# Attention's h rows made on GpSimd, the last two tiles' experts chosen together, and two shorter phase ends

**Trace summary.** The page is one execution under the profiler, slowest core; times in us unless marked ns, Lnnn a source line. Parts: engine busy times, 40 slices in busy tenths (PEclk is TensorE's granted clock), DMA queues, the critical chain, the costliest instruction groups (busy, mean ns, idle before and its releaser), DMA issues. The chain is left out here.

```text
span 3211.0 us, 56110 instructions
## 1 busy us (share of the span) xinstructions
PE 2834.3 (88%) x22975; PEld 1863.2 (58%) x22975; DVE 1447.4 (45%) x2929; ACT 769.0 (24%) x1478; POOL 407.2 (13%) x650
## 2 busy tenths in 40 slices
PE   7999999888776799998867666999999999999999
PEld 3556755544443345766433333488888776588843
DVE  3665768321111443656111112877754553355551
ACT  1224751122111322640111111421113231211100
POOL 0000220333332000120322221100000100100000
PEclk8999999999998899999988888999999999999999
DMA  8933033999999652035999998312221122323237
GB/s 328 355 113 110 1 134 131 386 416 427 426 426 426 245 131 85 7 139 212 387 426 428 426 426 350 133 65 88 79 105 53 54 77 84 88 79 105 105 135 270
DMA packets 190086, 679.43 MB, mean 212 GB/s; under 512 B 52766, under 2 KB 94222, under 8 KB 165830
## 3 DMA queue, kind: packets, MB, share of 16 engines
q1 hardware_dynamic: 178174, 655.56, 52.4%
q0 software_dynamic: 11616, 21.03, 1.7%
q10 hardware_dynamic: 104, 0.10, 0.0%
HBM read 653.37 MB, written 33.98 MB: 214 GB/s over the span
## 5 line engine op out<-in xcount | busy, mean ns | idle before, releaser
L2365 DVE TENSOR_TENSOR na_bias<-na_bias,pH 128x128 f32<-128x128 f32 x54 | 15.6, 288 | 386.2 <-ACT na_bias L2350 386.2
L2365 DVE TENSOR_TENSOR room<-room,pH 128x128 f32<-128x128 f32 x64 | 18.5, 289 | 377.2 <-ACT room L2350 377.2
L2330 PE MATMUL pH<-room 128*32 128x256 f32 x1856 | 112.3, 397 | 25.3 <-DMA room<-in_moe_w 25.3
L2330 PE MATMUL pH<-w,na_bias 128*32 128x256 f32 x1472 | 94.9, 416 | 39.6 <-DMA w<-in_moe_w 39.6
L2330 PE MATMUL pH<-room,na_bias 128*32 128x256 f32 x1472 | 96.2, 420 | 37.8 <-DMA room<-in_moe_w 37.8
L1583 PE MATMUL pT<-ident,early 128*128 128x128 f32 x672 | 112.2, 286 | 14.1 <-ACT early L1713 4.2
L1549 PE MATMUL pS<-room 64*128 64x256 f32 (+1 forms) x816 | 107.9, 393 | 7.5 <-ACT early L1702 4.1
L2330 PE MATMUL pH<-w,room 128*32 128x256 f32 x1728 | 104.5, 397 | 10.3 <-DMA w<-in_moe_w 10.3
L2330 PEld LDWEIGHTS pH<-room 128*32 128x32 f32 x1856 | 62.0, 115 | 70.8 <-issue 34.1
L1583 PEld LDWEIGHTS pT<-ident,early 128*128 128x128 f32 x672 | 73.2, 142 | 47.9 <-issue 27.0
L2330 PEld LDWEIGHTS pH<-w,na_bias 128*32 128x32 f32 x1472 | 50.9, 120 | 81.1 <-issue 56.1
(11 more groups left out here) (750 smaller groups left out, 5960.6 us busy)
## 6 DMA issues: line engine op xcount, KB each, us to landing
w<-in_moe_w SPq DMA_DIRECT2D x92, 2048.0 KB, 51.8
room<-in_moe_w SPq DMA_DIRECT2D x48, 2048.0 KB
early<-in_moe_w SPq DMA_DIRECT2D x32, 2048.0 KB
mw<-in_mod_w SPq DMA_DIRECT2D x24, 2048.0 KB, 10.4
ring<-in_w_ff_down SPq DMA_DIRECT2D x33, 1024.0 KB, 4.8
ring<-in_w_in SPq DMA_DIRECT2D x15, 2048.0 KB, 7.9
turned_rows<-in_moe_w SPq DMA_DIRECT2D x8, 2048.0 KB
na_bias<-in_moe_w SPq DMA_DIRECT2D x8, 2048.0 KB
```

The lines of the kernel that those rows point to most:

```text
L2330: last = pe.matmul(pH[strip(s), 0:2 * P].rearrange("p (j n) -> p j n", j=2), xT[:, k, :], slot_of(g, "w13", b)[:, :, k, s * P:(s + 1) * P] ...
L2365: dve.tensor_tensor(hh[:], hs[:], pH[:, P:2 * P], ALU.mult).then_inc(gated, 1)
```

**Starting point.**

- time, median of 3 runs: 3214.45 us (3212.08 to 3218.81)
- profiled execution, time: 3213.11 us
- its span: 3211.0 us
- TensorE busy: 2834.3 us, 88%
- VectorE busy: 1447.4 us, 45%
- ScalarE busy: 769.0 us, 24%
- GpSimd busy: 407.2 us, 13%
- mean granted TensorE clock: 0.964
- HBM over the span: 214 GB/s

**Task.**

```python
h = layer_norm(ALPHA * h + gate * (attention @ w_out), g, b)       # h_mid; f = modulate(h)
g_logits = f @ w_group + b_group                                   # 4 groups
g_idx = top_k(g_logits, 1)
e_logits = (f @ w_router + b_router)[group g_idx]                  # 8 of 32 experts
top_v, top_i = top_k(e_logits, 2)                                  # two experts per token
...
h = layer_norm(ALPHA * h_mid + gate * sum_of_two_experts, g, b)    # combine, with the norm rows g and b
...
q, k, v = (rms_norm(h) @ w_in)                                     # dilated attention's q, k (rotated) and v
```

**Change tried.** The h rows are made by GpSimd, by half rows, from the same normalised r, and VectorE waits for them before it overwrites r. The second last tile's choice of experts is left out of its place between the two halves of the last tile; its logits alone are taken there, and both tiles are chosen together at the end (`choose_two`). TensorE's filler products at the end go from 27 to 18. The norm rows are loaded after the first tile instead of the second. The last unit of the rope phase signals its products one by one, its P3 goes to another bank, and its outputs are written directly into `dv`. The diff, with declarations left out:

```diff
+
+            for n in range(total):
+                for half in range(2):
+                    x = columns(half)
+                    pool.wait_ge(n_ready, 2 * n + half + 1)
+                    step(pool.tensor_tensor(h[:, n % 2, x], r[:, x], lrow[:, 0, x], ALU.mult))
+                    pool.tensor_tensor(h[:, n % 2, x], h[:, n % 2, x], lrow[:, 1, x], ALU.add).then_inc(h_ready, 1)
...
                 dve.wait_ge(mixed, 2 * n + half + 1)
+                if n:
+                    dve.wait_ge(h_ready, 2 * (n - 1) + half + 1)
                 dve.tensor_tensor(r[:, x], pS[n % 2][:, x], mrow[:, v, 0, x], ALU.mult).then_inc(x_used, 1)
...
+            def take_logits(n):
+                dve.wait_ge(routed, n + 1)
+                dve.tensor_tensor(logits[:, n, :], pO[:, 36 * n:36 * n + 36], rb[:], ALU.add).then_inc(logged, 1)
+
+            def choose_two(a):
+
+                tiles, x, both_tmp, oh = slice(a, a + 2), gates.x, gates.tmp, gates.oh
+
+                def top(at, n_src):
+                    return gates.m[:, tiles, at:at + 1].broadcast_to([P, 2, n_src])
+
+                def first_max(src, n_src, m_at, out, compare):
+
+                    tmp = both_tmp[:, :, 0:n_src]
+                    down = gates.down[:, 0:n_src].rearrange("p (o n) -> p o n", o=1).broadcast_to([P, 2, n_src])
+                    step(dve.tensor_reduce(gates.m[:, tiles, m_at:m_at + 1], src, AX.X, ALU.max))
+                    step(dve.tensor_tensor(tmp, src, top(m_at, n_src), ALU.is_equal))
+                    step(dve.tensor_tensor(tmp, tmp, down, ALU.mult))
+                    step(dve.tensor_reduce(gates.m[:, tiles, 8:9], tmp, AX.X, ALU.max))
+                    step(dve.tensor_tensor(out, tmp, top(8, n_src), compare))
+
+                dve.wait_ge(logged, a + 2)
+                other = both_tmp[:, :, NG:2 * NG]
+                first_max(logits[:, tiles, 0:NG], NG, 0, other, ALU.not_equal)
+                for n in range(2):
+                    last = dve.scalar_tensor_tensor(out=x[:, n].rearrange("p (a b) -> p a b", a=NG),
+                                                    in0=other[:, n].rearrange("p (a o) -> p a o", o=1).broadcast_to([P, NG, EPG]), scalar=NEG,
+                                                    in1=logits[:, a + n, NG:36].rearrange("p (a b) -> p a b", a=NG), op0=ALU.mult, op1=ALU.add)
+                step(last)
+                first_max(x, NE, 1, oh[:, 0, tiles], ALU.is_equal)
+                step(dve.scalar_tensor_tensor(out=x, in0=oh[:, 0, tiles], scalar=-1e38, in1=x, op0=ALU.mult, op1=ALU.add))
+                first_max(x, NE, 2, oh[:, 1, tiles], ALU.is_equal)
+                step(dve.tensor_tensor(gates.both[:, tiles], oh[:, 0, tiles], oh[:, 1, tiles], ALU.add))
+                for n in (a, a + 1):
+                    step(dve.tensor_tensor(gates.upto[:, n + 1], gates.upto[:, n], gates.both[:, n], ALU.add))
+
...
-                m, tmp, x, oh = gates.m[:, n], gates.tmp, gates.x, gates.oh
+                m, tmp, x, oh = gates.m[:, n], gates.tmp[:, 0], gates.x[:, 0], gates.oh
...
                 if n == total - 1:
-                    choose(n - 1)
+                    take_logits(n - 1)
                 add_rows(n, 1)
...
                     dve.tensor_tensor(f[:, x], f[:, x], mrow[:, v, 1, x], ALU.add).then_inc(f_ready, 1)
-                step(dve.tensor_tensor(h[:, n % 2], r[:], lrow[:, 0], ALU.mult))
-                dve.tensor_tensor(h[:, n % 2], h[:, n % 2], lrow[:, 1], ALU.add).then_inc(h_ready, 1)
                 if 0 < n < total - 1:
                     choose(n - 1)
-            choose(total - 1)
+            take_logits(total - 1)
+            choose_two(total - 2)
...
                     sp.dma_start(gate[:], g["mods"][l, 0:1, 5 * D:6 * D].broadcast_to([P, D])).then_inc(gate_in, 16)
-                if t == 1:
+                if t == 0:
                     for i, x in enumerate((g["ln_g"], g["ln_b"])):
...
                     of_w, of_x = factors[name]
+                    to = banks[0][:, 0:HT] if last_unit(q, b) and name == "P3" else place_of(b, name)
                     for k in range(C // 2):
                         at_w, at_x = (of_w[:, k, unit], of_x[:, k]) if q < NQK else (of_x[:, k, unit], of_w[:, k])
-                        last = pe.matmul(place_of(b, name), at_w, at_x, start=(k == 0), stop=(k == C // 2 - 1))
+                        last = pe.matmul(to, at_w, at_x, start=(k == 0), stop=(k == C // 2 - 1))
                 return last
...
                     pe.wait_ge(s_made, q + 2 if q else b + 1)
-                    products(q, b, ("P6", "P7", "P5", "P4", "P3")).then_inc(raised[b], 1)
+                    if last_unit(q, b):
+                        products(q, b, ("P6", "P7", "P5")).then_inc(raised[b], 1)
+                        products(q, b, ("P4",)).then_inc(fourth, 1)
+                        pe.wait_ge(posted[0], q + 1)
+                        products(q, b, ("P3",)).then_inc(third, 1)
+                    else:
+                        products(q, b, ("P6", "P7", "P5", "P4", "P3")).then_inc(raised[b], 1)
...
                     act.activation(Z[:, 6 + b], place_of(b, "P1"), ACT.Copy).then_inc(taken[b], 1)
+                    if last_unit(q, b):
+                        act.wait_ge(outer_made, 1)
+                        act.activation(dv[:, b, q - NQK, 0:HN], Z[:, 1], ACT.Copy)
+                        act.activation(dv[:, b + 2, q - NQK, HN:2 * HN], Z[:, 4], ACT.Copy)
+                        continue
                     act.wait_ge(posted[b], q + 1)
...
                 step(dve.tensor_tensor(Z[:, 5], Z[:, 0], place_of(b, "P7"), ALU.add))
+                if last_unit(q, b):
+                    dve.tensor_tensor(Z[:, 0:5:4], Z[:, 0:6:5], twice(place_of(b, "P5"), HT), ALU.add).then_inc(outer_made, 1)
+                    dve.wait_ge(outer_made, 1)
+                    dve.wait_ge(fourth, 1)
+                    dve.tensor_tensor(dv[:, b, q - NQK, HN:2 * HN], Z[:, 5], place_of(b, "P4"), ALU.add)
+                    dve.wait_ge(third, 1)
+                    dve.tensor_tensor(dv[:, b + 2, q - NQK, 0:HN], Z[:, 0], banks[0][:, 0:HT], ALU.add)
+                    return
                 step(dve.tensor_tensor(Z[:, 0:5:4], Z[:, 0:6:5], twice(place_of(b, "P5"), HT), ALU.add))
...
```

More of the change, by code:

```diff
@@ L1464, in _ @@
                 sp.dma_start(g["f"][tile(n), :], f[:]).then_inc(f_stored, 16)
-                sp.wait_ge(h_ready, n + 1)
+                sp.wait_ge(h_ready, 2 * (n + 1))
                 sp.dma_start(g["h_mid"][tile(n), :], h[:, n % 2]).then_inc(h_stored, 16)
@@ L1910, in choose @@
                     dve.wait_ge(prepared, 1)
-                dve.wait_ge(routed, n + 1)
-                dve.tensor_tensor(logits[:, n, :], pO[:, 36 * n:36 * n + 36], rb[:], ALU.add).then_inc(logged, 1)
+                take_logits(n)
                 dve.wait_ge(logged, n + 1)
@@ L1971 @@
 PIECE = 2
-BUSY = {"rows": 27, "half": 5, "gates": 17, "listed": 3, "begun": 4, "slots": 9, "table": 3, "rows_in": 26, "units": 3, "sums": 16, "tile": 12}
+BUSY = {"rows": 18, "half": 5, "gates": 17, "listed": 3, "begun": 4, "slots": 9, "table": 3, "rows_in": 26, "units": 3, "sums": 16, "tile": 12}
 W13, W2 = 2 * C * DE, DE // P * D
@@ L2005, in __init__ @@
         self.token, self.row1, self.strip = self.take(NTILE), self.take(2 * nt), self.take(1)
-        self.down, self.x, self.tmp, self.og = self.take(NE), self.take(NE), self.take(NE), self.take(NG)
+        self.down, self.x, self.tmp, self.og = self.take(NE), self.take(2, NE), self.take(2, NE), self.take(NG)
         self.oh, self.both, self.upto = self.take(2, nt, NE), self.take(nt, NE), self.take(nt + 1, NE)
@@ L3210, in rope_phase @@
         raised, taken, posted = (ph.sems(k) for k in ("raised", "taken", "posted"))
-        x_ready, x_used, s_made, order, mask_in = (ph.sem(n) for n in ("x_ready", "x_used", "s_made", "order", "mask_in"))
+        x_ready, x_used, s_made, order, mask_in, fourth, third, outer_made = (
+            ph.sem(n) for n in ("x_ready", "x_used", "s_made", "order", "mask_in", "fourth", "third", "outer_made"))
         block = ph.block()
@@ L3218, in weights, with last_unit @@
             return ring[:, (ROPE_JOB + q) % RING]
+        def last_unit(q, b):
+            return q == NQK + NV - 1 and b == 1
         def place_of(b, name):
@@ L3232, in _ @@
                 sp.wait_ge(raised[1], j - 1 - ROPE_JOB)
+                if j == GATE_JOB + 1:
+                    sp.wait_ge(third, 1)
                 load_weights(sp, g, j)
```

**After the run.** Change in run time: +0.19%.

The changed kernel takes 3220.58 us (median of 22 runs), the kernel before 3214.91 us in as many runs: a ratio of 1.0019, 95% interval 1.0012 to 1.0025. It is slower, by 5.7 us.

The account below looks back on a forecast made before the run. TensorE was taken to bound the attention tails, with shifts passing whole into weight streaming. Terms: +11 +2.8 -2.3 -3.6 = +7.9 us, put at +5 in case alternation bites less often: 3219 us, range 3204 to 3227.

Parts of the forecast that it names:

- the attention tails: Attention phase, tail over token tiles: TensorE bounds it, so taking h's two operations from VectorE shortens nothing by itself.
- the f chain: VectorE's operations making f per tile: four h operations fall on it, three delay f's second half, 3.5 us.
- One hold-up: Attention tails: a half-row h operation on GpSimd delays a VectorE operation with two SBUF inputs by 1.2 us.
- the slack of 1.8 us: Layer 0 tail: VectorE finishes f's second half 1.8 us before TensorE turns it, leaving 1.7 us waiting per tile.
- The last tile of each layer: End of each layer: 3.2 us gained, 3.5 lost to alternation, 1.1 to the joint choice; 1.4 lost per layer.
- The rope phase's end: Last unit of the rope phase: copies and sums shrink to one sum of 0.6 us, gaining 3.6 us.
- The norm rows' 2.3 us: Later phases: the wait of 2.62 us for the norm rows nearly vanishes, gaining 2.3 us.
- the combine phase's gain: The 2.3 us expected from the norm rows' wait nearly vanishing.
- the alternation: GpSimd's tensor_tensor and VectorE's two-SBUF-input operations exclude each other; biting less often was why +5 replaced +7.9.
- the strongest counter-case: GpSimd's operations find gaps; tails gain 2.1 us each, later phases 5.9: 3204 us; chance of faster 0.24.

**Why the prediction came out as it did.**

**The main cause.** The kernel became 5.7 us slower (ratio 1.0019, 1.0012 to 1.0025) because GpSimd's h operations hold up VectorE's operations on f. That costs 13 us and outweighs some 7 us that the rest of the change brings. With h put back on VectorE alone the changed kernel took 3207.4 us; with nothing but h's move the kernel before took 3229.2 us. Both sides agree: the move costs 13 us in the one, 14.6 in the other.

**TensorE has no use for what VectorE is spared.** The prediction said that in the attention tails TensorE sets the pace, so that taking h's 2.4 us per tile from VectorE brings nothing. That held: behind its first sixteen products, layer 0's projection took 92.45 us in the kernel before, in the changed kernel with h put back on VectorE, and again with h on GpSimd but started behind f. (The first sixteen, which h does not touch, ran at 1.2 GHz in part in some profiles and took 8.67 us there instead of 7.10, so they are left out of the comparison.)

**How the engines hold each other up.** The prediction took from an earlier place in the trace that a GpSimd tensor_tensor and a VectorE operation with two SBUF inputs alternate, and put them into the f chain three at a time. The trace after shows that sequence: 0.69, 1.64, 1.49, 0.69 and 1.64 us for operations that had taken 0.69, 0.69, 0.54, 0.69 and 0.69. The Trainium skill, "SBUF — State Buffer", section "Who interferes with whom", says that a VectorE instruction with two SBUF inputs contends with a GpSimd instruction that reads SBUF, and that whoever issues first has the shared ports for the whole instruction; by that rule, the trace agrees for tensor_tensor on both engines. With GpSimd reading one tensor the measurement departs from the second half of it: VectorE's operation ended 0.34 us before GpSimd's did and lost 0.3 us only.

**The term that was mis-sized.** One hold-up was put at 1.2 us, half a full-row GpSimd operation. It is 0.95 us: GpSimd has 1.1 us left to run when VectorE's next operation is issued, and that operation then ends 0.55 us behind GpSimd's instead of needing its full 0.69. The earlier place in the trace showed this too: VectorE's product of 2.72 us ended at 2532.38, 0.55 us behind GpSimd's operation of 2.88 us. So f's second half comes 2.85 us late, not 3.5, and against the slack of 1.8 us TensorE waits about 1.05 us per middle tile, not 1.7. The projections of the two layers grew by 6.35 us (98.80 against 92.45) and 2.0 us (67.5 against 65.5) by this, 8.3 together, where 11 was taken (eight waits of 1.7 us are 13.6; it had 13 as the most). In layer 1 the second tile waits for the store of f anyway (3.9 us before, 3.1 after), which swallows a part.

**The last tile of each layer.** Put at 1.4 us lost per layer, 2.8 together; measured 2.5 and 0.5, 3.0 together, but by more terms than were named. In layer 0 the second half starts 3.14 us sooner, f comes 2.83 us later in it, and the joint choice is 1.06 us longer; the three terms had been put at 3.2, 3.5 and 1.1. Besides, TensorE was idle for 2.06 us twice, its granted clock fell from 1.00 to 0.70 and 0.63, the router product took 2.84 us instead of 1.93, and the shortened run of filler products still ended behind the choice of experts, which delayed the phase's end by another 0.8 us. Nine more filler products gave 1.6 us back in layer 0 and nothing in layer 1; the whole time stayed where it was (ratio 1.0019 again, 1.0010 to 1.0029, too wide to show 1.6 us).

**The later phases.** The rope phase's end was put at 3.6 us gained and measured 3.5. The norm rows' 2.3 us did not come: loading them earlier pushes the second tile's rows back, TensorE waits 5.66 us for them, 3.83 before, and VectorE 2.81 us for TensorE. The combine phase took 51.1 and 51.2 us in the two profiles with the old order, and 50.3 to 52.2 us in five with the new one; no gain can be told from these.

**The sum.** 8.3 + 3.0 - 0.8 - 3.5 = +7.0 us in these stages, with 51.1 less 50.3 for the combine phase. The medians differ by 5.7 us, 3.9 to 8.0 by the interval. The prediction's sum was +7.9: 2.7 us too much in the projections are set off in part by 1.5 us of the combine phase's gain that did not come. It put down +5 in case the alternation would bite less often. That reason did not come true: the alternation bit in full in nine of the ten tiles, and each hold-up cost a fifth less. That the forecast of 3219 us lies so near 3220.6 is in part luck.

**What the strongest counter-case missed.** It had GpSimd's operations find gaps, and 3204 us. Moving them behind f did find gaps for f, but not for VectorE: the small operations of the choice of experts were then held up in their turn, several of them from about 0.2 us to between 0.9 and 1.2 us, and the kernel took 3214.8 us (ratio 1.0003, 0.9993 to 1.0013). Layer 1's last tile lost more by this than layer 0's (19.22 against 17.97 us from the projection's end to the routing phase): TensorE's granted clock fell to 0.60 behind an idle stretch of 2.93 us, which cost 1.1 us. Not each of the other parts was run alone; that the joint choice and the rope phase bring their gains is read from stages in the profiles.

**What to carry to other kernels.**

Before work goes from VectorE to GpSimd, ask what VectorE does in the same microseconds: if its operations read two SBUF tensors, as GpSimd's do, the work is not parallel (a tensor_scalar with one was held up here as well), and it lands in the middle of a chain instead of behind it. Ask also whether the relieved engine sets the pace at all; here the relief was worth nothing and the hold-up 13 us. Where the move is wanted, GpSimd's tensor_scalar, which reads one tensor, disturbed far less here (0.3 us instead of 0.95). And before one profile is set against another, compare a stretch that the change doesn't touch: here sixteen untouched products differed by 1.6 us. Last, a load moved forward takes its place from the load that it passes.

**What the runs showed of the hardware.**

- A GpSimd tensor_tensor of 128x512 fp32 beside VectorE operations with two SBUF inputs took 1.77 us, and 1.26 us when no VectorE operation ran beside it (the first one of a tile in which VectorE waited for a DMA):

```profile
1461.20 1.26 POOL L1540 TENSOR_TENSOR h<-r,lrow 128x512 f32<-128x512 f32 x1 [10.19 <-DVE r L1983]
1462.54 1.26 POOL L1541 TENSOR_TENSOR h<-h,lrow 128x512 f32<-128x512 f32 x1
```

- A GpSimd tensor_scalar that reads one tensor took 1.5 to 2.0 us on the same tile, longer than the tensor_tensor alone, yet held VectorE's tensor_tensor up by 0.3 us only.
- VectorE's fp32 tensor_scalar with one SBUF tensor as input (and scalars per partition) was held up too beside a GpSimd tensor_tensor (1.49 us instead of 0.54).
- The hold-up hardly depends on the size of VectorE's operation: one on 128x4 values took 1.03 us instead of 0.22, one on 128x32 took 1.21 instead of 0.19, and one on 128x512 took 1.64 instead of 0.69.
- TensorE's granted clock fell behind some idle stretches of 2 to 3 us and not behind others: to 0.62 behind 2.50 us, not behind 2.55 us at the same place in another run. Four 128x512 products took 3.22 us instead of 1.88 then.
